# A two-layer encoder on one core: the listed expert blocks moved to the middle, VectorE's order in local attention, the first gather in column groups, and a shorter expert choice

## The chip, the cores and the metric

The kernel runs on one core of one Trainium2 chip. The time is the device time of one execution, in microseconds (us). Three executions of the kernel before took 1314.55, 1315.30 and 1315.99 us, so the median is 1315.3 us. One more execution was profiled. It took 1314.64 us, of which 1312.7 us lie between its first and its last instruction (the span).

The engines are named as in the profile. PE is TensorE, with PEld its weight loads. DVE is VectorE, ACT is ScalarE, POOL is GpSimd, and SP is SyncE, which issues nearly all transfers.

## The reference

Input x is 256 tokens by 1024 features, float32, and all the work is float32. Two layers run one after the other. Cut to what matters:

```
for l in range(2):
    h = rms_norm(x, norm_mix[l])
    dq, dk, dv, wq, wk, wv, gates = split(h @ w_in[l])      # w_in: 1024 x 4352
    o_diff = diff_attention(dq, dk, dv, ...)   # 4 heads, each the difference of two softmaxes
    o_win  = window_attention(wq, wk, wv, ...) # 8 query heads, 2 key heads, |i-j| <= 128, with a sink
    merged = sigmoid(g_d) * (o_diff @ P_d) + sigmoid(g_w) * (o_win @ P_w)
    x = x + merged @ w_out[l]
    t = rms_norm(x, norm_ffn[l])
    group  = argmax over 4 group logits of t            # top-1 group
    expert = the best 2 of the 8 experts of that group  # top-2, softmax weights
    x = x + sum over the 2 experts: weight * (silu(t @ w_gate[e]) * (t @ w_up[e])) @ w_down[e]
return rms_norm(x, norm_final)
```

There are 32 experts, each with three float32 matrices of 2 MB. An expert's weights are 6.29 MB, and a layer reads all 32 of them.

## The kernel before

**Stages of a layer.** First comes the mixing part: the projections, eight attention items, the merge, the output product and the router. After it come the 32 experts.

**Eight attention items.** Items 0 to 3 are the dense heads. Items 4 to 7 are the local ones, two query heads each. In item i, PE computes two tiles of gate products (L740 to L742), the scores of item i+1 (L779), the turned softmax weights of item i (L791) and the attention product (L810 for local items, and for two of them four transposes at L821). DVE's order for item i is: `weights` (L1511, L1512, L1524), which waits for ACT's exponentials; the low part of a gate weight tile (L1554); `logits_out` of item i+1 (L1493 to L1504); another low part (L1554); and then, for a local item, the low part of the attention output (L1622, and L1628 for two of them). L1622 waits for ACT's copy L1317. ACT does the exponentials (L1191, L1196), the gates' tanh (L1296), the high parts of gate weights (L1245), and the copies L1300 and L1317. These orders are written out by hand; no scheduler moves anything.

**The router.** PE transposes h (L713) into PSUM. For each of the two halves of the tokens, ACT copies the first four blocks (L1181) and DVE the other four (L1478). Products with the router weights give 40 logits per token (L943). `choose_group` and `choose_experts` on DVE (L1678 to L1697) find the best group, mask the other groups, and find two experts. PE counts ranks (L971 to L977), DVE builds the selection matrices (L1743), and `gather_first` (L986) fetches the tokens of expert 0, at most 32 rows, already transposed. Its 16 products have 128 columns of h as weights and 32 moving columns. ACT (L1361) and DVE (L1766) copy the result to SBUF.

**The experts.** Expert e has 32 slots. `expert_up` (L830) and `expert_down` (L842) put four column groups of 32 on the array at once. Weights live in three places of three matrices each; place 2 is the tile `late`. SP's list (L530 to L641) loads expert e+3 into the place of expert e: gate and up after `gu_done` of e, down after `down_done` of e. For expert 3, gate and up go in halves (L607), the first after half of expert 0's product (`gu_half`).

**Listed blocks.** Where more than 32 tokens choose an expert, the rest is done in extra rounds (`over_round`, L1062 on), each of which loads that expert's weights once more. Place `late` is kept free for it. The rounds run ahead of expert LISTED, which is 29. With none, SP skips the load. In this execution layer 1 has no such round and layer 2 has one, between experts 28 and 29.

**The end.** Expert 31's down matrix comes in two halves (L640, L641). `combine_last` adds its output, then the norm follows.

## Time and profile before

| | |
|---|---|
| median of three executions | 1315.3 us |
| the profiled execution, its span | 1314.64 us, 1312.7 us |
| PE, PEld, DVE, ACT busy | 74%, 52%, 34%, 24% of the span |
| granted clock of PE, mean | 0.896 |
| transfers | 473.49 MB, 361 GB/s over the span |

The page cuts the span into 40 slices of 32.8 us. Its line of GB/s stands at 426 to 428 in most slices of the expert stages and falls to between 129 and 192 in the mixing parts. Its chain of waits follows the execution back from the last instruction. An idle time in square brackets stands ahead of the instruction in whose row it is, with what ended it. A float32 product counts twice in the timeline's x. In a row of a stretch of time, busy time and count of each engine come first, then the granted clock (1.00 is 2.4 GHz), the busy share of the 16 transfer engines and GB/s.

### The profile page before, as it was taken

Reading aid. Unit: us, or ns where it says so; the run is one execution under the profiler, and the core shown is the slowest. Engines: PE = TensorE matmul, PEld = TensorE weight load, DVE = VectorE, ACT = ScalarE, POOL = GpSimd, SP = SyncE. Lnnn points to the kernel's source line nnn. Section 1 sums busy time; section 2 is a strip of 40 time slices with the busy share of each in tenths; the row PEclk is TensorE's granted clock in tenths of the full one; section 3 lists DMA queues with packets and bytes.
Section 4 is the critical chain, followed back from the end, with each engine's and each line's share of the span. In section 5 each row is a group of like instructions: output and inputs, shape, how many; then the busy total and the mean of one; then the engine's idle time right before and its main releaser. Section 6 shows DMA issues by size and latency. Waiting matters only on the chain.

```text
span 1312.7 us, 22248 instructions
## 1 busy us (share of the span) xinstructions
PE 974.4 (74%) x9854; PEld 687.1 (52%) x9854; DVE 450.1 (34%) x914; ACT 318.1 (24%) x697; POOL 13.3 (1%) x27
## 2 busy tenths in 40 slices
PE   7999999756666656557799999986566555666576
PEld 6998886433333323233499889853243323333343
DVE  5588673311122111211256867532211111112211
ACT  5477532100000001000345864311000100010002
POOL 1100000000000000000100000000000000000000
PEclk9999999988888888788999999998888878788879
DMA  9943378999999999999995354699999999999995
GB/s 334 370 183 140 134 284 368 426 427 427 426 427 427 427 427 427 427 427 424 391 371 193 129 178 192 267 427 426 428 426 427 427 428 426 428 427 427 427 426 222
DMA packets 57348, 473.49 MB, mean 361 GB/s; under 512 B 4137, under 2 KB 6245, under 8 KB 31520
## 3 DMA queue, kind: packets, MB, share of 16 engines
q1 hardware_dynamic: 55664, 466.45, 86.1%
q0 software_dynamic: 1584, 5.55, 1.4%
q8 instruction: 82, 1.34, 0.4%
q14 instruction: 18, 0.15, 0.0%
HBM read 470.91 MB, written 1.07 MB: 360 GB/s over the span
## 4 chain that ended last, share of the span: by engine, by line
DMA 51%; PE 39%; DVE 4%; ACT 4%; issue 1%; SPq 1%; DVEq 0%; ACTq 0%
DMA ring<-in_w_exp_up_dram 47%; PE psT L830 11%; DMA late<-in_w_exp_up_dram 3%; PE psT L842 2%; PE psT L740 2%; PE psT L741 2%; PE psT L742 2%; PE psA L740 1%; PE psA L923 1%; ACT h L1191 1%; PE psA L741 1%; PE psA L742 1%; PE psA L924 1%; PE psA L925 1%; PE psS L1000 1%
## 5 line engine op out<-in xcount | busy, mean ns | idle before, releaser
L1862 DVE TENSOR_TENSOR late<-moe,psT 128x128 f32<-128x128 f32 x64 | 23.9, 374 | 526.5 <-ACT moe L1414 526.5
L830 PE MATMUL psT<-ring,late 128*32 128x256 f32 x1408 | 110.3, 478 | 83.2 <-DMA ring<-in_w_exp_up_dram 75.0
L830 PE MATMUL psT<-ring,hT 128*32 128x256 f32 x1408 | 108.1, 475 | 78.2 <-DMA ring<-in_w_exp_up_dram 78.2
L1414 ACT ACTIVATE moe<-psT 128x128 f32<-128x128 f32 x64 | 17.8, 278 | 541.1 <-PE psT L830 541.1
L830 PEld LDWEIGHTS psT<-ring,late 128*32 128x32 f32 x1408 | 60.6, 136 | 132.1 <-issue 119.1
L830 PEld LDWEIGHTS psT<-ring,hT 128*32 128x32 f32 x1408 | 59.9, 135 | 123.5 <-issue 109.9
L842 PE MATMUL psT<-ring,late 128*32 128x256 f32 x1408 | 85.1, 382 | 39.8 <-DVE late L1864 27.6
L1424 ACT ACTIVATE hT<-psT 32x256 f32<-32x256 f32 x124 | 46.3, 373 | 209.2 <-PE psT L842 208.5
L1876 DVE COPY hT<-psT 32x256 f32<-32x256 f32 x124 | 52.6, 424 | 116.8 <-PE psT L842 116.0
L842 PEld LDWEIGHTS psT<-ring,late 128*32 128x32 f32 x1408 | 43.1, 109 | 83.9 <-DVE late L1864 49.3
L830 PE MATMUL psT<-late 128*32 128x256 f32 x640 | 47.6, 463 | 43.7 <-DMA late<-in_w_exp_up_dram 43.7
L830 PE MATMUL psT<-late,hT 128*32 128x256 f32 x640 | 50.2, 483 | 39.8 <-DMA late<-in_w_exp_up_dram 39.8
L740 PE MATMUL psA<-hT_hi_r,gate_hi_r 128*128 128x256 f32 x256 | 75.9, 296 | 2.5 <-DVE ring_r L1554 1.1
L741 PE MATMUL psA<-hT_r,gate_hi_r 128*128 128x256 f32 x256 | 73.0, 285 | 0.0
L742 PE MATMUL psA<-hT_hi_r,ring_r 128*128 128x256 f32 x256 | 72.6, 284 | 0.0
L1000 PEld LDWEIGHTS psS<-moe,h 128*128 128x128 f32 x512 | 58.4, 192 | 6.6 <-issue 6.6
L1000 PE MATMUL psS<-moe,h 128*128 128x128 f32 (+1 forms) x512 | 61.4, 278 | 0.0
L830 PEld LDWEIGHTS psT<-late 128*32 128x32 f32 x640 | 26.9, 132 | 64.5 <-issue 57.9
L830 PEld LDWEIGHTS psT<-late,hT 128*32 128x32 f32 x640 | 27.1, 138 | 62.0 <-issue 55.6
L740 PE MATMUL psT<-hT_hi_r,w_hi_r 128*128 128x256 f32 x208 | 59.1, 284 | 0.0
L741 PE MATMUL psT<-hT_r,w_hi_r 128*128 128x256 f32 x208 | 58.9, 283 | 0.0
L842 PE MATMUL psT<-late 128*32 128x256 f32 x672 | 40.6, 382 | 19.7 <-DVE late L1864 17.3
(362 smaller groups left out, 1729.3 us busy)
## 6 DMA issues: line engine op xcount, KB each, us to landing
ring<-in_w_exp_down_dram SPq DMA_DIRECT2D x44, 2048.0 KB, 39.3
ring<-in_w_exp_gate_dram SPq DMA_DIRECT2D x42, 2048.0 KB, 33.4
ring<-in_w_exp_up_dram SPq DMA_DIRECT2D x42, 2048.0 KB, 37.9
late<-in_w_exp_up_dram SPq DMA_DIRECT2D x21, 2048.0 KB, 38.2
late<-in_w_exp_gate_dram SPq DMA_DIRECT2D x21, 2048.0 KB, 33.6
late<-in_w_exp_down_dram SPq DMA_DIRECT2D x19, 2048.0 KB, 40.2
ring<-in_w_in_dram SPq DMA_DIRECT2D x16, 2048.0 KB, 23.5
ring<-in_w_out_dram SPq DMA_DIRECT2D x4, 2048.0 KB, 8.9
```

What stands on the lines that cost most here:

```text
L740: pe.matmul(acc, hi[:, k, :], h_hi[:, k, :], start=(k == 0), stop=False)
L741: pe.matmul(acc, hi[:, k, :], h_lo[:, k, :], start=False, stop=False)
L742: i = pe.matmul(acc, lo[:, k, :], h_hi[:, k, :], start=False, stop=(k == KD - 1))
L830: m = pe.matmul(psT[SLOTS * g:SLOTS * (g + 1), b, 0:2 * P], x_cols(k), gu[:, :, k, g * P:(g + 1) * P], start=(k == 0), stop=(k == KD - 1))
L842: m = pe.matmul(psT[SLOTS * g:SLOTS * (g + 1), b, S:2 * S], hidT[:, SLOTS * j:SLOTS * (j + 1)], dn[:, j, g * S:(g + 1) * S], start=(j == 0 ...
L923: pe.matmul(acc, hi[:, b, k, :], o_hi[:, k, :], start=(k == 0), stop=False)
L924: pe.matmul(acc, hi[:, b, k, :], o_lo[:, k, :], start=False, stop=False)
L1000: m = pe.matmul(psS[:, k // 4, k % 4 * P + first * SLOTS:(k % 4 + 1) * P], h[:, t, k * P:(k + 1) * P], sel[:, t, first:QUAD, :].rearrange( ...
L1414: act.activation(sg[:, :], psT[:, e % 2, 0:P], ACT.Silu).then_inc(sg_ready, 1)
L1424: m = act.activation(ys[SLOTS * j:SLOTS * (j + 1), g * S:(g + 1) * S], psT[SLOTS * g:SLOTS * (g + 1), e % 2, S:2 * S], ACT.Copy)
L1862: dve.tensor_tensor(hid_rows, by_row(sg[:, :]), by_row(psT[:, e % 2, P:2 * P]), ALU.mult).then_inc(hid_ready, 1)
L1876: m = dve.tensor_copy(ys[SLOTS * j:SLOTS * (j + 1), g * S:(g + 1) * S], psT[SLOTS * g:SLOTS * (g + 1), e % 2, S:2 * S])
```

## The change

1. Listed blocks go ahead of expert 17 (the 18th) where they stood ahead of expert 29. Places are counted anew from there: `(e - 17) % 3`. SP's list loads experts 17 and 18 into places 0 and 1, the listed block into `late`, then 19 into `late`, and goes on as before up to expert 31.
2. In local attention, DVE's low part of the output of item i-1 stands after `weights` and the first L1554 of item i.
3. `gather_first` takes the selection as weights and 256 columns of h as moving data, one column group for each of four blocks of 32 features: 8 products in place of 16. DVE turns the 32 by 32 blocks of the result into `first_xg`; ACT's share is gone.
4. Expert choice: the mask is one operation on the group comparison, and the two steps that added 1 to indices are gone. The group step keeps its four operations.
5. ACT copies all of the first token half of the router's transposes; DVE's copy L1478 of that half, ahead of its third output piece, is gone.
6. The norm ahead of the projections writes h in halves, and PE's transposes wait for one half at a time.

```
-LISTED = E - 3
+LISTED = 17
+LISTED_QUAD = LISTED // QUAD
 def place_of(e):
-    return e % PLACES if e < LISTED else e - LISTED
+    return (e if e < LISTED else e - LISTED) % PLACES
...
+                for i in range(3):
+                    expert(l, LISTED + 2, i)
+                for e in range(LISTED + PLACES, E):
+                    if e < E - 1:
+                        next_turn(e, e - PLACES)
+                        continue
...
                 def gather_first():
                     pe.wait_ge(h_scaled, l + 1)
                     pe.wait_ge(sel_ready, l * QUADS + 1)
-                    for k in range(KD):
-                        for t in range(TT):
-                            m = pe.matmul(psS[:, k // 4, k % 4 * P:k % 4 * P + SLOTS], h[:, t, k * P:(k + 1) * P],
-                                          sel[:, t, 0, :], start=(t == 0), stop=(t == TT - 1))
+                    for t in range(TT):
+                        for g in range(4):
+                            m = pe.matmul(psS[SLOTS * g:SLOTS * (g + 1), 0, 0:KD * SLOTS], sel[:, t, 0, :], group_of(h[:, t, :], g),
+                                          start=(t == 0), stop=(t == TT - 1))
+                    m.then_inc(first_psum, 1)
...
-                    dve.tensor_copy(xg[0][:, 4:8, 0:SLOTS], ...)
+                    dve.transpose(first_xg[:, :, :].rearrange("p k s -> p (k s)"), psS[:, 0, 0:KD * SLOTS]).then_inc(first_dve, 1)
...
                 for i in range(ITEMS):
                     weights(l, i, st)
                     if i:
                         gate_lo_weights(2 * i + 1)
+                    if i > DH:
+                        out_lo(i - 1)
                     if i + 1 < ITEMS:
                         logits_out(l, i + 1, st)
                         gate_lo_weights(2 * i + 2)
...
-                    st.then(dve.tensor_scalar(masked[:, t, :], tab[:, T_GROUP:T_GROUP + E], g_place[:, t:t + 1], NEG,
-                                              ALU.not_equal, ALU.mult))
-                    st.then_alone(dve.tensor_tensor(masked[:, t, :], masked[:, t, :], lg[:, t, RG:RW], ALU.add))
+                    st.then_alone(dve.scalar_tensor_tensor(
+                        masked[:, t, :].rearrange(by_group, g=GROUPS), g_other[:, t, :].unsqueeze(2).broadcast_to((P, GROUPS, PER_GROUP)),
+                        NEG, lg[:, t, RG:RW].rearrange(by_group, g=GROUPS), ALU.mult, ALU.add))
...
-                    st.then(dve.tensor_scalar(e_place[:, t, :], e_at[:, t, 0:2], 1.0, None, ALU.add))
...
-                for i in range(3):
-                    if i == 2:
-                        copy_hT(l, 0)
-                    add_piece(i)
-                for i in range(3, ADDS_MIX):
+                for i in range(ADDS_MIX):
                     add_piece(i)
```

DVE in items 6 and 7 of local attention, before (`sums`, `rec` and `h` are the softmax weights, `ring_r` a gate weight tile's low part, `mx` and `nmx` the maxima of the next item, `ow_lo_r` and `od_lo_r` the low parts of attention outputs):

```order
L1622 TENSOR_TENSOR ow_lo_r<-psO,ow_hi_r 128x256
L1628 TENSOR_TENSOR od_lo_r<-psO,od_hi_r 128x512
L1511 TENSOR_TENSOR sums<-sums,sinkexp 128x4
L1512 RECIPROCAL rec<-sums 128x4
L1524 TENSOR_TENSOR h<-h,rec 128x1024
L1554 TENSOR_TENSOR ring_r_50<-ring,gate_hi_r_62 128x8x128
L1493 SCALAR_TENSOR_TENSOR h<-psS,late 128x2x256 x2
```

And the same place now:

```order
L1521 TENSOR_TENSOR sums<-sums,sinkexp 128x4
L1522 RECIPROCAL rec<-sums 128x4
L1534 TENSOR_TENSOR h<-h,rec 128x1024
L1564 TENSOR_TENSOR ring_r_50<-ring,gate_hi_r_62 128x8x128
L1611 TENSOR_TENSOR ow_lo_r<-psO,ow_hi_r 128x256
L1616 TENSOR_TENSOR od_lo_r<-psO,od_hi_r 128x512
L1503 SCALAR_TENSOR_TENSOR h<-psS,late 128x2x256 x2
```

The two low parts moved from ahead of an item's softmax weights to behind its first gate tile.

PE around the first gather, before (L976 and L977 count ranks, L700 is warm-up work whose result nobody reads, L830 is expert 0's first product):

```order
L976 MATMUL psT<-mask,tab 128x32
L977 MATMUL psO<-mask,tab 1x32
L700 MATMUL psO<-tab 128x256 x2
L986 MATMUL psS<-moe,h 128x32 x16
L830 MATMUL psT<-ring,hT 32x256 x32
```

And now:

```order
L993 MATMUL psT<-mask,tab 128x32
L994 MATMUL psO<-mask,tab 1x32
L716 MATMUL psO<-tab 128x256 x2
L1007 MATMUL psS<-h,moe 32x256 x8
L847 MATMUL psT<-ring,late 32x256 x32
```

The gather is half as many products of eight times the moving columns, and expert 0 reads its tokens from `late`.

## Rows read from the trace of the kernel before

**Rows 1.** The page, chain that ended last, shares by engine and line.

```profile
DMA ring<-in_w_exp_up_dram 47%; PE psT L830 11%; DMA late<-in_w_exp_up_dram 3%; PE psT L842 2%; PE psT L740 2%; PE psT L741 2%; PE psT L742 2%; PE psA L740 1%; PE psA L923 1%; ACT h L1191 1%; PE psA L741 1%; PE psA L742 1%; PE psA L924 1%; PE psA L925 1%; PE psS L1000 1%
```

**Rows 2.** Stretches of time: PE, PEld, DVE, ACT, POOL, clock, transfer share, GB/s.

```profile
203.00:206.00 3.00, 3.00 (x32) 2.85 (x35) 0.29 (x2) 1.56 (x2) 0.00 (x0) 1.00 0.55 235
...
206.00:209.00 3.00, 3.00 (x64) 1.69 (x52) 1.87 (x11) 0.00 (x0) 0.00 (x0) 1.00 0.31 46
...
250.00:600.00 350.00, 213.62 (x2522) 122.66 (x2523) 62.77 (x155) 29.72 (x82) 0.00 (x0) 0.84 1.01 427
...
846.00:849.00 3.00, 3.00 (x40) 1.58 (x36) 0.87 (x4) 0.00 (x0) 0.00 (x0) 0.58 0.21 33
```

**Rows 3.** SP's issues in order of time, layer 1: the first half load.

```profile
207.60 0.33 SPq L607 DMA_DIRECT2D ring<-in_w_exp_gate_dram  x1
```

**Rows 4.** DVE in order of time (start, duration), items 6 and 7 of layer 1.

```profile
123.76 0.42 DVE L1622 TENSOR_TENSOR ow_lo_r<-psO,ow_hi_r 128x256 fp32r<-128x256 f32 x1 [1.82 <-ACT ow_hi_r L1317]
...
124.85 0.15 DVE L1511 TENSOR_TENSOR sums<-sums,sinkexp 128x4 f32<-128x4 f32 x1
...
135.55 0.15 DVE L1511 TENSOR_TENSOR sums<-sums,sinkexp 128x4 f32<-128x4 f32 x1
```

**Rows 5.** ACT in order of time, the last step of item 6's exponentials.

```profile
121.78 0.47 ACT L1196 ACTIVATE sinkexp<-nmx,sinks 128x2 f32<-128x2 f32 x2
```

**Rows 6.** PE in order of time, local items of layer 1.

```profile
115.82 1.09 PE L791 MATMUL psT<-tab,h 128*128 128x128 f32 x8 [0.40 <-DVE h L1524]
...
116.96 0.38 PE L740 MATMUL psA<-hT_hi_r,gate_hi_r 128*128 128x256 f32 x1
...
121.40 0.36 PE L740 MATMUL psA<-hT_hi_r,gate_hi_r 128*128 128x256 f32 x1
...
124.41 1.13 PE L779 MATMUL psS<-kdup,late 64*128 64x256 f32 x8
...
137.23 1.09 PE L791 MATMUL psT<-tab,h 128*128 128x128 f32 x8 [2.05 <-DVE h L1524]
...
143.94 0.39 PE L923 MATMUL psA<-od_hi_r,gate_hi_r 128*128 128x256 f32 x1
```

**Rows 7.** A stretch of time: the gate products of item 7, layer 1.

```profile
137.50:140.00 2.50, 2.46 (x16) 2.22 (x15) 0.81 (x1) 1.64 (x2) 0.00 (x0) 0.71 0.00 0
```

**Rows 8.** DVE in order of time, second expert choice of layer 1.

```profile
198.61 0.24 DVE L1686 TENSOR_SCALAR masked<-tab,g_place 128x32 f32<-128x32 f32 x1
...
199.86 0.17 DVE L1691 TENSOR_SCALAR e_place<-e_at 128x2 f32<-128x2 uint32 x1
```

**Rows 9.** PE in order of time, ranks and first gather of layer 1.

```profile
200.57 0.41 PE L976 MATMUL psT<-mask,tab 128*128 128x32 f32 x2 [0.33 <-DVE mask L1695]
...
202.02 3.65 PE L986 MATMUL psS<-moe,h 128*128 128x32 f32 x32
```

**Rows 10.** Groups by line and form: DVE's block transpose, DVE's copy from PSUM.

```profile
L1864 DVE STREAM_TRANSPOSE late<-late 128x128 f32<-128x128 f32 x64 | 20.0, 312 | 2.2
...
L1876 DVE COPY hT<-psT 32x256 f32<-32x256 f32 x124 | 52.6, 424 | 116.8 <-PE psT L842 116.0
```

**Rows 11.** PE in order of time, expert 31 of layer 1, then of layer 2.

```profile
637.50 5.02 PE L830 MATMUL psT<-late 128*32 128x256 f32 x64 [3.00 <-DMA late<-in_w_exp_up_dram]
...
643.67 1.93 PE L842 MATMUL psT<-late 128*32 128x256 f32 x32 [1.15 <-DVE late L1864]
...
1296.48 3.66 PE L830 MATMUL psT<-late 128*32 128x256 f32 x64
```

**Rows 12.** SP in order of time, expert 31's up matrix in layer 2.

```profile
1265.87 0.42 SPq L535 DMA_DIRECT2D late<-in_w_exp_up_dram  x1
```

**Rows 13.** The landing of that transfer, from its issue.

```profile
DMA to landing us min/median/max: 27.0/27.0/27.0
```

**Rows 14.** PE in order of time, expert 28 of layer 2.

```profile
1232.74 6.05 PE L830 MATMUL psT<-ring,late 128*32 128x256 f32 x64 [7.85 <-DMA ring<-in_w_exp_up_dram]
```

**Rows 15.** PE in order of time, layer 2's start: warm-up products.

```profile
647.70 3.72 PE L700 MATMUL psA<-tab 128*128 128x256 f32 x16
```

119 lines of the change are left out of this document (59 added, 60 removed).

## The prediction

> **What bounds the kernel now.** I read the page's chain of waits first. Half of it is waiting for expert weights, and the rest is mostly PE with some ACT and DVE [rows 1]. The reader is to see two kinds of time. In the expert stages transfers are the limit: over 350 us they move 427 GB/s at a busy share of 1.01 while PE is busy for 214 us of them [rows 2]. An expert's 6.29 MB then take 14.7 us, and a faster engine gains nothing there. In the mixing parts the chain goes over the engines, and what they save is saved.
>
> The seam between the two decides how much of a saving passes. In layer 1 the transfers queued by the mixing part end at about 204.65 us: the stretch from 203 moves 235 GB/s for 3 us, which is 1.65 us at full rate. The next one, half of expert 3, is issued at 207.60 [rows 3], and the stretch from 206 to 209 moves 46 GB/s [rows 2]. So transfers are idle for about 4.3 us, and layer 2 shows the same (33 GB/s from 846 to 849). Up to 4.3 us saved in the router and the first gather comes through whole; more would run into the queue. What is saved ahead of the output product shifts the queue as well and has no such cap.
>
> **Local attention.** DVE starts item 6's weights at 124.85 and item 7's at 135.55, a period of 10.70 us [rows 4]. ACT has finished item 6's exponentials at 121.78 + 0.47 = 122.25 [rows 5], so DVE is 2.6 us late. It waited 1.82 us for ACT's copy of the previous output, and then spent 124.85 - 123.76 = 1.09 us on low parts. In the new order the wait goes and the 1.09 us stay in the loop: 10.70 - 2.60 + 1.09 = 9.2 us.
>
> PE then is late next. Its work per item is 1.14 (turning the weights, 115.82 to 116.96), 4.44 (gate tile, attention, turned outputs, to 121.40), 3.01 (gate tile, to 124.41) and about 1.07 (scores), in all 9.66 us [rows 6]. So PE sets the pace. Item 5's turn waited 0.40 us for DVE and can begin at 115.42. Item 6's begins at 125.08, and item 7's, without new scores, at 125.08 + 9.66 - 1.07 = 133.67, where it was 137.23. After it come 1.14 + 3.0 + about 1.0 us, and the merge begins at 138.8 where it was 143.94. That is 5.1 us. Of these, 1.6 come from the clock: turn, gate tile and attention took 6.71 us there, at a granted clock of 0.71 [rows 7] after PE had idled 2.05 us [rows 6]. With no idle of that kind I expect 1.00. In layer 2 I take a little less: 10.0 us for both. Bounds for one layer: nothing, if the new wait replaces the old, and 2.88 us more than PE's sum allows cannot be had, so 5.3 at best.
>
> The moved low part waits for the same ACT copy. That copy was ready about 1.5 us behind the exponentials (122.25 to 123.76). Four operations now stand ahead, two of them of 1024 elements; a copy of 256 elements takes 0.42 us [rows 10], so the four take over 2 us and cover the wait. Queued behind it are the next item's scores and ACT's exponentials, and PE's attention product waits for the freed bank. That product stands 4.2 us behind the turn, later than the new place.
>
> **Expert choice.** Of the second choice, which alone is on the path, 0.24 and 0.17 us go [rows 8]; the mask operation has three operands now, and I add 0.05. PE waited 0.33 us for the mask [rows 9] and then has warm-up work, so I take 0.33 per layer, with 0.2 and 0.45 as bounds.
>
> **First gather.** It took 3.65 us from 202.02 [rows 9], and expert 0 followed at once. Now there are 8 products in column groups. Of that kind, 32 take 3.66 us [rows 11], so 8 take 0.92. Then DVE turns 256 columns from PSUM. The trace has the turn only for 128 columns from SBUF, 0.31, and the copy of 256 from PSUM, 0.42 [rows 10]. The bounds are 0.31 and twice 0.42; I take 0.45, nearest to the copy. With 0.2 for two hand-overs that is 1.57, a gain of 2.1 us, between 1.7 and 2.2. With the choice it is 2.4 per layer, under the 4.3 of the seam: 4.8 us.
>
> The group of 32 products in 3.66 us shows four column groups at work together, since a product of 256 columns alone shows 0.38 us in the same trace [rows 6]. The Trainium skill, TensorE: Matmul & The Clock Gate, section Packing small matmuls, says weight loads overlap running products only when their row group differs, and here all four share it. By that rule the 8 products would take 3.7 us, the stage would lose 0.65 us, and the kernel would gain 5.5 us less. The trace speaks against it.
>
> **Listed blocks.** Layer 2 moves the same bytes in both kernels. What changes is the end. Expert 31's up matrix landed at 1265.87 + 27.0 = 1292.87 [rows 12, 13], but PE came to it only at 1296.48 [rows 11], as the round between experts 28 and 29 had made it late. With the round in the middle, PE has the time of twelve experts to catch up. Then it starts 3.6 us earlier, as in layer 1, where it waited 3.00 us for the transfer. But after such a wait its product took 5.02 us, not 3.66, and the down product began 6.17 us after the start, against 4.8: 1.35 us are given back. I take 2.25 us, between 0.9 and 3.6. The transfer rate at the end is uneven, so the landing is no firm number. The Trainium skill, DMA: Bandwidth & Descriptors, section Queues, rings and completion order, says that completion is not in order of issue and hangs on the slowest engine; four experts of 14.7 us behind expert 28's up [rows 14] would land at 1291.5 us, 1.4 sooner, if all engines were even, and the gain would be that much more.
>
> Does the middle hold the transfers up? Behind expert 28's up the queue held its down (4.9 us), the block, 29 and 30, in all 49 us; the late place was free for 31 after 33.1 us (1232.74 to 1265.87) [rows 12, 14]. That leaves 16 us, and expert 16 stands to its round as 28 did. In layer 1, with no block, the late place stays empty for a while. After expert 15's up the queue holds 19.6 us of work and 17 is issued after one product, 6 us. I cost it at nothing.
>
> **The rest at nothing.** The norm in halves adds two small operations per layer; at the 0.15 us of the smallest [rows 4] that is 0.6 us in all at worst. It gains nothing, since PE's warm-up work lasts until the whole row is there: from 647.70 for 3.72 us [rows 15]. ACT's second copy hides behind PE's last two output pieces; uncovered it costs about 0.42 per layer [rows 10]. DVE's freed time there is not on the path. POOL's issues start half a row earlier and wait for nothing new.
>
> **Sum.** 10.0 + 4.8 + 2.25 = 17.05 us. The profiled execution took 1314.64, so 1297.6; the median stands 0.66 higher: 1298.3 us.
>
> **Rivals.**
> - The moved low part stalls in its new place, or ACT becomes the bound, so that half of the attention gain is lost: 5 us, 1303.3. For it speaks that the new loop (9.2) and PE's sum (9.66) are close; against it the cover counted above.
> - Column groups serialize: 1298.3 + 5.5 = 1303.8. Rows 11 speak against.
> - The clock and the landing fall well. Layer 2's first expert ran at a clock of 0.58 [rows 2]; 3 us at full clock instead would give 1.2. Expert 31 at full clock gives 1.35. Together: 1295.8.
> - Slower: the streams lose a place. If SP's list, held at the block's release (layer 2) or at expert 15's product (layer 1), lets the queue drain for as long as one expert, each layer pays 14.7 us: 1298.3 + 29.4 = 1327.7. It decides from the point at which the margins above are used up, 16 and 13.6 us, and turns the sign when the idle passes 17 us in all. Against it stands the end of layer 1, where the same list with an empty place ran without idle.
>
> **How the numbers follow.** Forecast 0.60, its own range 1296.5 to 1301. Stall in attention 0.15, serial columns 0.04, clock and landing 0.15, slower by a drained queue 0.04, anything else 0.02. The range 1294.5 to 1304 holds all but the slower cases and some of the tails. About 0.2% (2.6 us) is what a measurement tells from no change: faster 0.94, within 0.02, slower 0.04.
>
> **What would show it.** DVE's waits for L1317's copy in items 5 to 7 gone or under 0.5 us, a period near 9.7 us, PE without idle ahead of item 7's turn, and its clock at 1.00 up to the merge. The first gather to expert 0's start in 1.6 us, with 8 products at about 0.11 us each. Transfers idle about 2 us at the seam. In layer 2 expert 31's product waits for its transfer and starts 3.6 us earlier against the first half load. A stretch in the middle below 420 GB/s would prove the drained queue; a gather above 3 us the serial columns; a period of 10.7 the stall.

## The result

The changed kernel took 1293.24 us (median of 4 runs, 1293.09 to 1294.3), the kernel before 1314.94 us beside it (1314.55 to 1315.99). The ratio is 0.9829, 95% interval 0.9815 to 0.9842: 1.7% faster, 21.7 us. The forecast was 1298.3 us with a range of 1294.5 to 1304.0, so the sign was right and the gain too small: the time lies 1.3 us below the range. A second measurement on another chip (e13 below) gave 0.9828, 0.9812 to 0.9844.

The profiled execution of the changed kernel took 1293.3 us, its span 1291.3. From its page, the span, PE's row, and the shares of the chain that ended last:

```profile
span 1291.3 us, 22176 instructions
...
PE 967.1 (75%) x9822; PEld 679.6 (53%) x9822; DVE 448.5 (35%) x908; ACT 318.7 (25%) x697; POOL 13.9 (1%) x27
...
DMA 51%; PE 43%; ACT 2%; DVE 2%; issue 1%; SPq 1%; DVEq 0%; ACTq 0%
DMA late<-in_w_exp_up_dram 26%; DMA ring<-in_w_exp_up_dram 24%; PE psT L847 11%; PE psT L859 2%; PE psA L757 2%; PE psT L757 2%; PE psT L758 2%; PE psT L759 2%; PE psA L758 2%; PE psA L759 2%; PE psS L1020 1%; PE psA L940 1%; PE psA L941 1%; PE psA L942 1%; PE psS L796 1%
```

The chain is of the same kind as before: half of it is transfers of expert weights. Their two kinds have other shares: up matrices into `late` 26% and into the other two places 24%, where [rows 1] have 3% and 47%.

**Local attention.** PE in order of time, items 5 to 7 of layer 1, the answer to [rows 6]. L808 turns an item's weights, L757 begins a gate tile, L796 the next scores, L940 the merge:

```profile
115.27 1.09 PE L808 MATMUL psT<-tab,h 128*128 128x128 f32 x8
116.12 0.36 PE L757 MATMUL psA<-hT_hi_r,gate_hi_r 128*128 128x256 f32 x1
...
120.54 0.37 PE L757 MATMUL psA<-hT_hi_r,gate_hi_r 128*128 128x256 f32 x1
...
123.55 1.14 PE L796 MATMUL psS<-kdup,late 64*128 64x256 f32 x8
124.61 1.09 PE L808 MATMUL psT<-tab,h 128*128 128x128 f32 x8
...
132.81 0.38 PE L808 MATMUL psT<-tab,h 128*128 128x128 f32 x2
...
137.62 0.39 PE L940 MATMUL psA<-od_hi_r,gate_hi_r 128*128 128x256 f32 x1
```

No row has a wait any more; PE sets the pace at 9.34 us per item (115.27 to 124.61), where it was 10.70. The merge begins at 137.62, not at 143.94. DVE, the answer to [rows 4]:

```profile
121.07 0.16 DVE L1521 TENSOR_TENSOR sums<-sums,sinkexp 128x4 f32<-128x4 f32 x1 [0.34 <-ACT sinkexp L1218]
123.76 0.41 DVE L1611 TENSOR_TENSOR ow_lo_r<-psO,ow_hi_r 128x256 fp32r<-128x256 f32 x1
...
130.19 0.16 DVE L1521 TENSOR_TENSOR sums<-sums,sinkexp 128x4 f32<-128x4 f32 x1 [1.22 <-ACT sinkexp L1218]
```

The low part (L1611) has lost its wait of 1.82 us. DVE now waits for ACT's exponentials, 0.34 and 1.22 us, and that costs nothing, since PE is the later one.

**Expert choice and first gather.** PE, then DVE, then SP in order of time, layer 1:

```profile
195.13 1.07 PE L1007 MATMUL psS<-h,moe 128*32 128x256 f32 x16
196.77 3.66 PE L847 MATMUL psT<-ring,late 128*32 128x256 f32 x64 [0.57 <-DVE late L1777]
```

```profile
196.27 0.45 DVE L1777 STREAM_TRANSPOSE late<-psS 128x256 f32<-128x256 f32 x1 [1.40 <-PE psS L1007]
```

```profile
198.77 0.33 SPq L614 DMA_DIRECT2D ring<-in_w_exp_gate_dram  x1
```

The gather's 8 products take 1.07 us (16 entries, two to a product), the block transpose of 256 columns from PSUM 0.45, and expert 0's product starts 1.64 us behind the gather's start, where it was 3.58 (205.60 - 202.02, the second in [rows 9]). The first half load is issued at 198.77, 8.83 us earlier than in [rows 3]; 6.3 of them come from attention. The stretches at the seam, layer 1 and then layer 2, answer to [rows 2]:

```profile
197.00:200.00 3.00, 3.00 (x60) 1.81 (x56) 1.62 (x8) 0.00 (x0) 0.00 (x0) 1.00 0.51 183
200.00:203.00 3.00, 3.00 (x32) 2.64 (x24) 0.69 (x2) 0.77 (x2) 0.00 (x0) 1.00 0.92 341
828.00:831.00 3.00, 3.00 (x58) 1.64 (x48) 1.13 (x6) 0.07 (x1) 0.00 (x0) 1.00 0.50 120
```

In layer 2 the clock is 1.00 where it was 0.58. The two stretches of layer 1 move 1.57 MB in 6 us, which at 427 GB/s is 3.7 us of transfers, so they are idle for about 2.3 us; those of [rows 2] leave 4.0 by the same working.

**The listed blocks and the end.** The round stands in the middle of layer 2 now. PE around it: its gather (L1090), the listed block's product (1059.15), the next expert's (1078.91):

```profile
1051.14 6.77 PE L1090 MATMUL psS<-kdup,h 128*128 128x32 f32 x32 [3.61 <-DVE kdup L1825]
...
1059.15 6.58 PE L847 MATMUL psT<-late,kdup 128*32 128x256 f32 x64 [0.81 <-ACT wv L1395]
...
1078.91 5.25 PE L847 MATMUL psT<-ring,hT 128*32 128x256 f32 x64 [2.53 <-issue]
```

The transfers run through it at full rate (share 1.01, 427 GB/s over 120 us):

```profile
1000.00:1120.00 120.00, 83.25 (x902) 47.86 (x895) 23.66 (x56) 11.55 (x32) 0.00 (x0) 0.82 1.01 427
```

Expert 31 in layer 2, PE, then the issue of its up matrix, then the times from issue to landing of two transfers, its gate matrix (the least) and its up matrix (the most), answers to [rows 11 to 13]:

```profile
1273.62 5.18 PE L847 MATMUL psT<-late 128*32 128x256 f32 x64 [3.03 <-DMA late<-in_w_exp_up_dram]
1279.94 1.93 PE L859 MATMUL psT<-late 128*32 128x256 f32 x32 [1.14 <-DVE late L1874]
```

```profile
1234.80 0.43 SPq L542 DMA_DIRECT2D late<-in_w_exp_up_dram  x1
```

```profile
DMA to landing us min/median/max: 34.1/36.4/38.7
```

PE now waits 3.03 us for the transfer, which lands at 1234.80 + 38.7 = 1273.5.

### The profile page after: what moved, and what is told of

The parts are those of the page before. It is cut to its first block, busy times and chain, and to the rows that moved or that the text cites. A ratio compares the mean times of both kernels' runs of the same rounds, so it can differ in the third digit from the quotient of the medians.

```text
span 1291.3 us, 22176 instructions
## 1 busy us (share of the span) xinstructions
PE 967.1 (75%) x9822; PEld 679.6 (53%) x9822; DVE 448.5 (35%) x908; ACT 318.7 (25%) x697; POOL 13.9 (1%) x27
## 3 DMA queue, kind: packets, MB, share of 16 engines
HBM read 470.91 MB, written 1.07 MB: 365 GB/s over the span
## 4 chain that ended last, share of the span: by engine, by line
DMA 51%; PE 43%; ACT 2%; DVE 2%; issue 1%; SPq 1%; DVEq 0%; ACTq 0%
DMA late<-in_w_exp_up_dram 26%; DMA ring<-in_w_exp_up_dram 24%; PE psT L847 11%; PE psT L859 2%; PE psA L757 2%; PE psT L757 2%; PE psT L758 2%; PE psT L759 2%; PE psA L758 2%; PE psA L759 2%; PE psS L1020 1%; PE psA L940 1%; PE psA L941 1%; PE psA L942 1%; PE psS L796 1%
## 5 line engine op out<-in xcount | busy, mean ns | idle before, releaser
L847 PE MATMUL psT<-ring,hT 128*32 128x256 f32 x1280 | 101.7, 487 | 81.1 <-DMA ring<-in_w_exp_up_dram 72.9
L847 PEld LDWEIGHTS psT<-ring,late 128*32 128x32 f32 x1536 | 63.2, 130 | 122.4 <-issue 104.2
L847 PEld LDWEIGHTS psT<-ring,hT 128*32 128x32 f32 x1280 | 54.8, 139 | 127.4 <-issue 115.5
L847 PE MATMUL psT<-late 128*32 128x256 f32 x640 | 53.3, 505 | 51.9 <-DMA late<-in_w_exp_up_dram 51.9
L859 PEld LDWEIGHTS psT<-ring,late 128*32 128x32 f32 x1408 | 43.1, 109 | 83.1 <-DVE late L1874 51.0
L757 PE MATMUL psA<-hT_hi_r,gate_hi_r 128*128 128x256 f32 x256 | 74.4, 291 | 2.3 <-DVE ring_r L1564 1.1
L757 PE MATMUL psT<-hT_hi_r,w_hi_r 128*128 128x256 f32 x208 | 59.1, 284 | 0.0
L859 PE MATMUL psT<-late 128*32 128x256 f32 x672 | 40.6, 382 | 19.5 <-DVE late L1874 18.3
## 6 DMA issues: line engine op xcount, KB each, us to landing
ring<-in_w_exp_down_dram SPq DMA_DIRECT2D x44, 2048.0 KB, 38.7
```

The costliest lines, as they stand in the source:

```text
L757: pe.matmul(acc, hi[:, k, :], h_hi[:, k, :], start=(k == 0), stop=False)
L847: m = pe.matmul(psT[SLOTS * g:SLOTS * (g + 1), b, 0:2 * P], x_cols(k), gu[:, :, k, g * P:(g + 1) * P], start=(k == 0), stop=(k == KD - 1))
L859: m = pe.matmul(psT[SLOTS * g:SLOTS * (g + 1), b, S:2 * S], hidT[:, SLOTS * j:SLOTS * (j + 1)], dn[:, j, g * S:(g + 1) * S], start=(j == 0 ...
```

## One table for all profiles

A single time of this kernel hides where it comes from, and the times of the kernel before differ: 1312.8 to 1317.8 us on the chips of the experiments. So each profile was cut at marks that every kernel has, and the same stretch compared over all of them. In us; "half" is the issue of the first half load of expert 3 (of its first quarter in e11 and e12), "L2" the first product of layer 2. The clock of four places is shown as the time of what runs there: from item 7's turn to the merge (5.17 at full clock in the old order, 6.4 to 6.7 when it falls), and expert 0's product (3.66, or 5 to 5.4).

| profile | to merge 1 | merge to half | half to L2 | L2 to merge 2 | merge to half | half to end | turn to merge, layers 1, 2 | expert 0, layers 1, 2 |
|---|---|---|---|---|---|---|---|---|
| before | 143.94 | 63.66 | 446.78 | 128.38 | 64.76 | 465.18 | 6.71, 6.43 | 3.66, 5.35 |
| e7 before again | 142.30 | 64.88 | 446.90 | 127.12 | 65.26 | 468.54 | 5.17, 5.17 | 5.35, 5.29 |
| e1 attention | 137.63 | 63.64 | 447.05 | 122.46 | 65.07 | 468.55 | 4.81, 4.81 | 3.66, 5.35 |
| e2 listed | 142.31 | 63.65 | 446.39 | 128.42 | 63.64 | 460.59 | 5.16, 6.46 | 3.66, 3.66 |
| e3 gather | 142.34 | 61.81 | 446.90 | 128.68 | 61.80 | 463.87 | 5.17, 6.69 | 3.66, 3.66 |
| e4 choice | 143.74 | 63.15 | 446.90 | 128.49 | 63.18 | 467.04 | 5.17, 6.53 | 3.66, 3.66 |
| e5 rest | 142.37 | 63.49 | 446.48 | 128.44 | 64.62 | 464.10 | 5.17, 6.45 | 3.66, 5.35 |
| e9 unlisted | 137.62 | 61.16 | 447.88 | 122.45 | 61.16 | 471.53 | 4.81, 4.81 | 3.66, 3.66 |
| after | 137.62 | 61.15 | 446.79 | 122.44 | 61.20 | 462.10 | 4.81, 4.81 | 3.66, 3.66 |
| e13 after again | 137.61 | 61.19 | 445.00 | 122.44 | 61.18 | 462.08 | 4.81, 4.81 | 3.66, 3.66 |
| e10 split last | 137.58 | 61.16 | 444.39 | 122.46 | 61.18 | 460.53 | 4.81, 4.81 | 3.66, 3.66 |
| e14 split last | 137.57 | 61.14 | 444.75 | 122.44 | 61.16 | 461.54 | 4.81, 4.81 | 3.66, 3.66 |
| e6 warm turn | 143.92 | 63.64 | 448.69 | 127.16 | 65.28 | 468.31 | 4.80, 4.81 | 3.66, 5.05 |
| e8 warm last | 137.62 | 61.17 | 447.58 | 122.44 | 61.15 | 462.64 | 4.81, 4.81 | 3.66, 3.66 |
| e11 seam | 139.21 | 60.26 | 446.34 | 122.45 | 60.32 | 463.42 | 4.81, 4.80 | 3.66, 3.66 |
| e12 both | 137.75 | 60.27 | 447.19 | 122.46 | 60.29 | 462.44 | 4.81, 4.81 | 3.66, 3.66 |
| e15 old gather | 138.96 | 63.03 | 447.37 | 122.43 | 62.99 | 463.42 | 4.81, 4.81 | 3.66, 3.66 |

Four merges of layer 1 come 1.3 to 1.6 us later than those of their kind (e4, e6, e11, e15). In these four profiles the granted clock of the first 20 us is 0.91, in the other thirteen 1.00. So the start of the kernel is one more place that differs from one execution to the next, and none of the edits touches it.

## The experiments

### One part at a time

Five kernels are the kernel before with one part of the change each; together they are all of it. What each edit is can be read in the diff above; only its core is repeated.

**e1, the order of VectorE's work alone.**

```diff
                 for i in range(ITEMS):
                     weights(l, i, st)
                     if i:
                         gate_lo_weights(2 * i + 1)
+                    if i > DH:
+                        out_lo(i - 1)
```

> The kernel before with the low part of each local output moved behind the next item's weights, and nothing else. Theory (the moved low part is the whole of what the mixing parts gained): 6.2 us in layer 1 and 5.8 to 5.9 in layer 2, so 12.0 us in all, a time of about 1303; the merge of layer 1 begins at about 137.8, and the gate tile behind a local turn starts 0.85 us after the turn, not 1.14, as it no longer waits for VectorE's low weights. Rival (the working of the prediction was right and some of the 12 us belong to the norm halves or the copies): 10.0 us, a time of about 1305, merge at 138.8. In both the router and gather parts keep their times, and layer 2's first expert product stays at its clock of about 0.6.

Measured: 1306.15 us beside 1315.47, ratio 0.9922 (0.9908 to 0.9937), 10.3 us. The marks say 12: the merges begin at 137.63 and 122.46, to 0.02 us the times of the full change, so this part is the whole of what the mixing parts gained. The median's interval, 8.3 to 12.1 us, leaves the 12 at its edge, and the table says why. In layer 1 the clock behind item 7's idle time had fallen in the profile of the kernel before, and in none of the other five profiles with the old order (5.16 to 5.17). Against their merge at 142.30 to 142.37 the gain there is 4.7 us, not 6.3. With 5.9 in layer 2 that is 10.6, near the median. The rival's 10.0 lies near it too, but by luck: its sum books the fallen clock of layer 1 and takes PE's work per item too long. The profiled execution itself also lost 3.4 us behind the last half load (468.55 against 465.18), in a stretch that this edit does not touch; e9 comes back to it.

Why 6.3 and not the 5.1 of the forecast? The weight loads of the kernel before, between item 5's turn and its gate tile:

```profile
116.96 0.19 PEld L740 LDWEIGHTS psA<-hT_hi_r,gate_hi_r 128*128 128x128 f32 x1 [0.28 <-DVE ring_r L1554]
```

The 1.14 us that the forecast read as the time of a turn [rows 6] hold a wait of 0.28 for DVE's low weights (`ring_r`). In the new order DVE has them ready, and the gate tile follows 0.85 us behind the turn (115.27 to 116.12 in the first fence of the result).

**e2, the listed blocks alone.**

```diff
-LISTED = E - 3
+LISTED = 17
```

> The kernel before with the listed blocks between the 17th and 18th expert, and nothing else. Theory (the end of layer 2 is set by the landing of expert 31's up matrix, whose transfer starts with the place it goes to, and all 3.1 us seen in the full change are this part's): 3.1 us, a time of about 1312, expert 31's product waits about 3 us for the transfer. Rival (only the catching-up of TensorE counts, and the rest came from transfers that moved less unevenly because the seam was tighter): 2.2 us, about 1312.8. No stretch of the middle of layer 2 below 420 GB/s in either.

Measured: 1310.98 us, ratio 0.9970 (0.9958 to 0.9982), 3.9 us; in the profile the stretch from the last half load to the end is 4.6 us shorter, of which 1.5 come from the clock: expert 31's product took 3.66 us here, and 5.18 in the full change behind the same wait. PE waits 3.01 us for expert 31's transfer as expected:

```profile
1288.86 0.42 PE L842 MATMUL psT<-late 128*32 128x256 f32 x4 [3.01 <-DMA late<-in_w_exp_up_dram]
```

That is 444.45 us behind the half load, 4.5 earlier than the 448.96 of the kernel before (1296.48 in [rows 11], less its half load at 847.52, the sum of the table's first five columns). The median lies above both numbers expected, but its interval, 2.4 to 5.5 us, still holds the 3.1 of the theory.

**e3, the first gather alone.**

```diff
-                    for k in range(KD):
-                        for t in range(TT):
-                            m = pe.matmul(psS[:, k // 4, k % 4 * P:k % 4 * P + SLOTS], h[:, t, k * P:(k + 1) * P],
-                                          sel[:, t, 0, :], start=(t == 0), stop=(t == TT - 1))
+                    for t in range(TT):
+                        for g in range(4):
+                            m = pe.matmul(psS[SLOTS * g:SLOTS * (g + 1), 0, 0:KD * SLOTS], sel[:, t, 0, :], group_of(h[:, t, :], g),
+                                          start=(t == 0), stop=(t == TT - 1))
```

> The kernel before with the first gather in column groups and the block transpose, and nothing else. Theory (each layer saves 2.1 us, and layer 2's first expert product keeps its low clock): 4.2 us, a time of about 1310.7. Rival (the shorter gather leaves less of TensorE's sparse work ahead of the expert, so layer 2's first product runs at full clock as in the full change, 1.1 to 1.2 us more): 5.4 us, about 1309.5. Column groups one after the other would show as 8 products in 3 us or more.

Measured: 1308.68 us, ratio 0.9957 (0.9942 to 0.9972), 5.6 us. From merge to half load it is 61.81 in both layers: 1.84 us less than the 63.65 of a layer whose clock stayed up, and 2.95 less than the 64.76 of layer 2 before. So in the profile the number of the rival came out; the median's interval, 3.7 to 7.6 us, holds the 4.2 of the theory as well. Whether the rival's reason holds is left to e15.

**e4, the shorter choice alone.**

```diff
-                    st.then(dve.tensor_scalar(masked[:, t, :], tab[:, T_GROUP:T_GROUP + E], g_place[:, t:t + 1], NEG,
-                                              ALU.not_equal, ALU.mult))
-                    st.then_alone(dve.tensor_tensor(masked[:, t, :], masked[:, t, :], lg[:, t, RG:RW], ALU.add))
+                    st.then_alone(dve.scalar_tensor_tensor(
+                        masked[:, t, :].rearrange(by_group, g=GROUPS), g_other[:, t, :].unsqueeze(2).broadcast_to((P, GROUPS, PER_GROUP)),
+                        NEG, lg[:, t, RG:RW].rearrange(by_group, g=GROUPS), ALU.mult, ALU.add))
```

> The kernel before with the shorter expert choice, and nothing else. Theory: 0.33 us per layer as TensorE's wait for the mask goes, 0.7 in all, a time of about 1314.2. Rival (the shorter choice also lets layer 2's first product run at full clock): 1.8 us, about 1313.1. Second rival (ScalarE's scaled rows or VectorE's selection, not the mask, end last ahead of the gather): no gain, 1314.9.

Measured: 1314.61 us, ratio 0.9996 (0.9985 to 1.0007), which alone would say nothing. The marks say 0.50 and 0.47 us less than 63.65 per layer, a little over the 0.33 expected. DVE's operation with three operands and PE's ranks in this kernel, the answers to [rows 8 and 9]:

```profile
198.37 0.19 DVE L1688 SCALAR_TENSOR_TENSOR masked<-g_other,lg 128x32 f32<-128x32 f32 x1
```

```profile
199.85 0.41 PE L976 MATMUL psT<-mask,tab 128*128 128x32 f32 x2
```

The operation takes 0.19 us, no more than the addition it replaces, so nothing had to be added for its third operand; PE no longer waits for the mask. From the start of the mask operation to that of L1695, the last step ahead of the ranks, DVE took 1.71 us before (198.61 to 200.32) and takes 1.23 now (198.37 to 199.60): 0.48 less, and the marks show all of it.

**e5, the norm in halves and ScalarE's second copy.**

> The kernel before with the norm in halves and with ScalarE making both copies of the first token tile, and nothing else. Theory (these cost and gain nothing beyond 0.1 us at the start, and the router part keeps its 19.5 us from the issue of expert 1's up matrix to the half load): no change within 0.5 us. Rival (the router part of the full change was 17.04 us long, 0.18 more than the gather's 1.84 and the choice's 0.46 explain, and this part gave it): 0.4 us faster in all, and 19.3 us for that part.

Measured: 1315.31 us beside 1316.09, ratio 0.9996 (0.9985 to 1.0006). From merge to half load 63.49, 0.16 less than 63.65: the rival's reading is right, and its gain is too small for a time to show. The parts of this stretch now add up: 1.84 + 0.48 + 0.16 = 2.48 us, and 63.65 - 61.16 = 2.49. The medians add up as well: the five ratios make 1.6% together, the full change has 1.7%.

### What the clock does by itself

**e7, the kernel before once more.**

> The kernel before once more, for its profile. Theory (whether the clock falls behind the same idle time differs from one execution to the next): the start of item 7's turn and its idle time of 2.05 us as before, within 0.1, but the time from the turn to the merge in layer 1 either 5.2 or 6.7 us, layer 2's first expert product either 3.7 or 5.3 us, and expert 31's product in layer 2 between 447 and 452.5 us behind the half load. Rival (the clock in these places belongs to the kernel): 6.7, 5.3 and 449.0 again.

Measured: 1314.70 us (1312.18 to 1317.71), and a profile of 1315.0 us of span. PE around the last turn of layer 1, and the clock behind it:

```profile
137.13 0.44 PE L791 MATMUL psT<-tab,h 128*128 128x128 f32 x2 [2.04 <-DVE h L1524]
```

```profile
142.30 0.39 PE L923 MATMUL psA<-od_hi_r,gate_hi_r 128*128 128x256 f32 x1
```

```profile
137.50:140.00 2.50, 2.46 (x21) 2.22 (x20) 0.71 (x1) 1.74 (x2) 0.00 (x0) 1.00 0.00 0
```

Put beside [rows 6 and 7]: the same idle time (2.04 us, and 2.05 there), the same 2.46 us of busy PE in the stretch, but 21 matmuls where there were 16, at 1.00 where it was 0.71. From the turn to the merge it took 1.54 us less (5.17, not 6.71), and the program is the same. In the same execution the clock fell in a place where it had stayed up, expert 0's product in layer 1:

```profile
204.00:207.00 3.00, 3.00 (x37) 1.58 (x40) 2.16 (x11) 0.00 (x0) 0.00 (x0) 0.58 0.00 0
```

So the clock behind a short idle time is a matter of the execution. Of the six profiles with the old order of attention without warm-up work, it fell behind item 7's idle time in one in layer 1 and in five in layer 2. The Trainium skill, TensorE: Matmul & The Clock Gate, section What's actually happening, says that one and the same kernel shows a different number of slow products at its start from run to run. The table agrees: the first 20 us had a clock of 0.91 in four of seventeen profiles and 1.00 in the rest.

**e6, warm-up work ahead of the last turn.** The kernel before with:

```diff
                             if i + 1 < ITEMS:
                                 scores(l, i + 1)
+                            else:
+                                pe.wait_ge(scores_read, l * ITEMS + ITEMS)
+                                keep_warm(psS[:, 0, :], 6)
                             turn_weights(l, i)
```

> The kernel before, with six warm-up products put into TensorE's idle time ahead of the last local item's turned weights, so that it idles 0.4 us there and not 2.05. No wait is shortened. Theory (the fallen clock behind that idle is a cost of its own, beside the waits): from the turn to the merge 5.2 us in both layers; layer 2 gains 1.3 to 1.5 us each time, layer 1 only in executions in which the clock fell (one of four profiles without the new order), so 1.3 to 2.0 us in the median. Rival (the clock falls there for another reason than TensorE's idle time): still 6.4 to 6.7 us behind the turn in layer 2 and no gain. Rival (the products delay the turn): a loss of up to 0.5 us.

Measured: 1313.23 us beside 1316.09, ratio 0.9985 (0.9969 to 1.0001). Layer 2 from its first product to the merge: 127.16, 1.2 to 1.5 less than in the profiles with a fallen clock, and the 127.12 of e7, whose clock stayed up. The stretch behind the turn, in this kernel and then in the kernel before:

```profile
778.00:781.00 3.00, 3.00 (x25) 2.87 (x24) 1.30 (x2) 1.32 (x2) 0.00 (x0) 1.00 0.00 0
```

```profile
778.00:781.00 3.00, 3.00 (x19) 3.00 (x18) 1.11 (x1) 2.81 (x3) 0.00 (x0) 0.62 0.03 5
```

With the idle time filled, the clock stayed up in both layers of this profile, which speaks against the first rival. It is one profile, though, and without warm-up work the clock stayed up in layer 2 in one of six, so it is not shown. The second rival holds in part: six warm-up products took 2.75 us, not 1.7, as each is carried out as two matmuls of 0.23 us, and the turn came 0.4 us late. The median's interval reaches 1, so no gain is shown by the times.

**e8, warm-up work ahead of expert 31's product.** The changed kernel with:

```diff
                         combine_three()
+                        keep_warm(psA[:, 1, :], 9)
```

> The changed kernel, with nine warm-up products put into TensorE's wait for expert 31's up matrix in both layers. Theory (the product there takes 5.0 to 5.3 us, not 3.66, only because TensorE idled 3.0 us): 3.66 us in both layers, 1.5 us per layer, 3.0 in all, a ratio to the kernel before of 0.981. Rival (the down matrix, not the product, is late by then): the product is shorter, but the down product waits for its transfer and the gain is under 1 us.

Measured: 1293.42 us, ratio 0.9826 (0.9810 to 0.9842): no gain over the change. PE in layer 1:

```profile
626.79 4.05 PE L716 MATMUL psA<-tab 128*128 128x256 f32 x18
630.77 3.66 PE L847 MATMUL psT<-late 128*32 128x256 f32 x64
```

The product has its 3.66 us, as the theory says, but the warm-up took 4.05 us where the wait was 3.0, and in layer 2 the product starts 446.4 us behind the half load, 2.0 later than in the change. Of these, 0.8 come from the warm-up work, which outlasts the wait, and 1.2 from an execution in which PE reached the combine ahead of it later (1268.86, 438.9 us behind the half load, where the change has 437.7). Together they took the gain of 1.5 back. The matrix had landed 2.2 us before the product began, so nine products were too many, the same mistake in size as in e6; the rival about the down matrix did not show.

### The end of layer 2

**e9, the change with the listed blocks back in their old place.**

> The changed kernel with the listed blocks back between experts 28 and 29 (all other parts of the change kept). Six profiles with the blocks there show expert 31's product in layer 2 at 447.7 to 452.4 us behind the half load, as TensorE is still catching up, and three with them in the middle at 444.4 to 446.4, when its matrix lands. Theory (the blocks' old place costs 3.3 to 8 us, less 1.5 where the product then runs at full clock, and a different amount in each execution with the clock of the products around the round): 4 to 5 us slower than the change in the median, a ratio to the kernel before of 0.986, and a wider spread. Rival (the end is worth what the prediction said): 2.25 us, 0.9845, with the spread of the change.

Measured: 1297.89 us (1295.85 to 1303.75) beside 1315.37, ratio 0.9862 (0.9843 to 0.9881): 4.6 us slower than the change, the theory's number, with a spread of 7.9 us over four executions where the change has 3.6 over five (e13). The interval's end, 0.9843, does not shut out the rival's 0.9845. PE from the round to expert 31 in its profile, a late one:

```profile
1228.43 7.04 PE L1078 MATMUL psS<-kdup,h 128*128 128x32 f32 x32 [3.25 <-DVE kdup L1813]
...
1247.60 6.33 PE L1095 MATMUL psA<-gain_ffn,wv 32*128 32x512 f32 x8 [1.75 <-ACT gain_ffn L1388]
1261.22 5.75 PE L835 MATMUL psT<-ring,late 128*32 128x256 f32 x64 [7.29 <-issue]
...
1285.59 3.66 PE L835 MATMUL psT<-late 128*32 128x256 f32 x64
```

The same rows in the kernel before:

```profile
1247.53 6.74 PE L1070 MATMUL psS<-kdup,h 128*128 128x32 f32 x32 [3.24 <-DVE kdup L1815]
...
1265.28 4.49 PE L1087 MATMUL psA<-gain_ffn,wv 32*128 32x512 f32 x8 [1.75 <-ACT gain_ffn L1384]
1271.55 4.97 PE L830 MATMUL psT<-ring,late 128*32 128x256 f32 x50 [1.79 <-issue]
1276.81 1.06 PE L830 MATMUL psT<-ring,late 128*32 128x256 f32 x14 [0.29 <-issue]
```

In this place the seven profiles with the blocks near the end differ most: from the half load to the end they take 463.87 to 471.53 us, and the four with the blocks in the middle 460.59 to 463.42. The times alone do not show it, as e2 has a spread of 6.5 us over six executions and the kernel before beside it 4.4 over 24. The round's gather has 32 products of 32 columns, 3.65 us at full clock [rows 9], and took 6.3 to 7.0 here; the combine behind it 4.49 or 6.33; and ahead of the next product PE sat 1.8 or 7.3 us on "issue", that is, on nothing that the profile shows. (In eight of the seventeen profiles these 1.6 to 1.8 us are put down to DVE's addition to `x`, so the shortest of them is probably that wait; what is above it has no releaser.) With the round near the end all of it is on the path: expert 31's product starts 447.7 to 455.3 us behind the half load in the seven profiles with the old place and without warm-up work. In the middle the same costs occur (6.77, 5.81 and 2.53 us in the changed kernel) and a dozen experts of waiting for transfers hide them: 444.3 to 445.6 us in the four profiles with the blocks in the middle and no edit at the end or the seam (the change twice, e2, e15). The landing itself did not move: expert 31's up matrix lands 444.2 to 445.7 us behind the half load in the seven profiles with the old place, and 444.2 to 445.5 in these four.

**e10 and e14, expert 31's product in two passes.** The changed kernel with:

```diff
+            def last_up(x_cols, gu, b, arrives, loaded):
+
+                for i in range(2):
+                    pe.wait_ge(arrives[i], loaded)
+                    for k in range(KD):
+                        for g in range(4):
+                            m = pe.matmul(psT[SLOTS * g:SLOTS * (g + 1), b, i * P:(i + 1) * P], x_cols(k),
+                                          gu[:, i, k, g * P:(g + 1) * P], start=(k == 0), stop=(k == KD - 1))
+                return m
...
-                    pe.wait_ge(arrives[0], loaded)
-                    pe.wait_ge(arrives[1], loaded)
+                    if e < E - 1:
+                        pe.wait_ge(arrives[0], loaded)
+                        pe.wait_ge(arrives[1], loaded)
```

> The changed kernel, with expert 31's product in two passes: the gate matrix as soon as it is there, and the up matrix when that lands. In the changed kernel the gate landed 5.0 us ahead of the up matrix, and TensorE was free 3.0 us ahead of it. Theory (each layer's end hangs on that landing): behind it 1.8 us of products at full clock where it was 5.2, then the down product waits for its second half, 5 us behind the up matrix; 2.4 us per layer, 4.8 in all, a ratio to the kernel before of 0.979. Rival (products of 128 columns take as long as those of 256): 3.7 us behind the landing, 1.5 per layer, 0.9807. Rival (TensorE's clock falls in the wait between the two passes): 1.5 per layer too.

Measured: 1290.23 us, ratio 0.9818 (0.9802 to 0.9835). PE at the end of layer 2:

```profile
1268.87 1.95 PE L859 MATMUL psT<-late 128*32 128x128 f32 x64
1271.86 1.95 PE L859 MATMUL psT<-late 128*32 128x128 f32 x64 [1.03 <-DMA late<-in_w_exp_up_dram]
1274.96 1.07 PE L869 MATMUL psT<-late 128*32 128x256 f32 x16 [1.15 <-DVE late L1888]
1276.76 1.07 PE L869 MATMUL psT<-late 128*32 128x256 f32 x16 [0.73 <-DMA late<-in_w_exp_down_dram]
```

The gate's pass (1268.87) lies ahead of the landing, only 1.95 us come behind it, and then the down matrix is late by 0.73 us, all as the theory has it. The marks give 2.4 us in layer 1 and 1.6 in layer 2, where this execution's transfer landed later against the half load. The products of 128 columns take about half the time (1.95 us a pass, 3.66 for the whole), and the clock stays up. The ratio, set against that of the change measured on another chip, said less; so both ran again side by side.

> The changed kernel once more. Theory (in it no clock falls but the one behind the wait for expert 31's up matrix): expert 0's product 3.66 us in both layers, from item 7's turn to the merge 4.8 us in both, expert 31's product in layer 2 at 444.4 to 444.6 us behind the half load; a ratio of 0.983. Rival (its clock comes and goes as in the kernel before): one of the first two is 1.5 us longer.

> The changed kernel with expert 31's product in two passes, on the same chip as the change. The first profile of it was 4.4 us shorter than that of the change, 2.4 us in each layer's end. Theory: 3 to 5 us faster than e13, a ratio to the kernel before of 0.980. Rival (the first median, 0.9818, is what it is worth): 1.5 us.

Measured: the change 1293.37 us (ratio 0.9828, 0.9812 to 0.9844), the split 1290.10 us (0.9796, 0.9781 to 0.9810), beside 1316.91. That is 3.3 us less than the change, at the low end of the 3 to 5 expected. It is the fastest kernel of this study. In e13 the clock stayed up at expert 0 and attention, as the theory says, but it also stayed up behind one of the two waits at the end (layer 1, 3.00 us of idle time, then a product of 3.66 us), for which the table has 445.00. Where this happens the split gains less, which may be why its median gain is under 4.8; no run counts how often it does.

### The seam

**e11, the first load of expert 3 in three pieces.** The changed kernel with:

```diff
-                for half in range(2):
-                    sp.wait_ge((gu_half, gu_done)[half], (l + 1, l * E + 1)[half])
+                for step in range(3):
+                    sp.wait_ge((gu_quarter, gu_half, gu_done)[step], (l + 1, l + 1, l * E + 1)[step])
                     for i in range(2):
-                        k = slice(half * KD // 2, (half + 1) * KD // 2)
+                        k = slice(*((0, 2), (2, 4), (4, KD))[step])
```

> The changed kernel, with the first load of expert 3 in three pieces: the first quarter of its gate and up matrices is issued after a quarter of expert 0's product, the second after half, the rest after all of it. Theory (transfers idle at the seam in each layer until this load, and what is issued earlier moves all of the stream): 0.9 us per layer, 1.8 in all, a ratio of 0.9815. Rival (the smaller pieces move at a lower rate or the two issues more on the queue delay the next ones): no gain, 0.9829.

Measured: 1293.26 us, ratio 0.9832 (0.9817 to 0.9847): the rival, no gain. The load is issued 0.9 us earlier against expert 0's product, yet expert 31's up matrix of layer 1, for which PE waits in both kernels, lands no earlier against that product: 630.02 - 198.34 = 431.7 us behind its start, and in the changed kernel 628.41 - 196.77 = 431.6. The stretches at the seam in this kernel:

```profile
199.00:202.00 3.00, 3.00 (x57) 1.63 (x49) 1.26 (x6) 0.00 (x0) 0.00 (x0) 1.00 0.64 179
202.00:205.00 3.00, 3.00 (x28) 3.00 (x28) 0.69 (x2) 0.77 (x2) 0.00 (x0) 1.00 0.95 300
```

and in the changed kernel:

```profile
199.00:202.00 3.00, 3.00 (x42) 2.24 (x35) 0.69 (x2) 0.28 (x1) 0.00 (x0) 1.00 0.72 227
202.00:205.00 3.00, 3.00 (x35) 2.57 (x37) 0.79 (x3) 0.88 (x2) 0.00 (x0) 1.00 1.01 421
```

The queues are busy at a share of 0.95 and move 300 GB/s, where 1.01 moved 421. Expert 0's product starts 1.57 us later in this kernel, so these stretches are not at the same point of the work. At the same point, 4 to 7 us behind that start, it is 317 GB/s at 0.95 and 404 at 0.99: the small pieces, of 512 KB, cost more of the engines' time for each byte than those of 1024 KB. Earlier and slower came out even. That the size of the pieces is the reason is read from these rows; no run took it apart.

**e12, both edits.**

> The changed kernel with both edits, the split product of expert 31 and the first load of expert 3 in three pieces. Theory (they lie at the two ends of one stream of transfers and add up): 6.6 us less than the change, a ratio to the kernel before of 0.978, about 1287 us. Rival (one of them is eaten by the other's limit): the better of the two alone.

Measured: 1291.88 us, ratio 0.9816 (0.9801 to 0.9831): by the ratio the better of the two alone (e10, 0.9818), as the rival says; its median is 1.7 us above e10's. The 0.978 of the theory is shut out.

### Does the old gather let the clock fall?

**e15, the change with the old first gather.**

> The changed kernel with the old first gather (32 products of 32 columns in a row, 3.65 us, and copies by two engines), all other parts kept. Theory (TensorE's clock falls behind the old gather in most executions): expert 0's product in layer 2 takes 5.0 to 5.4 us and the stage loses 1.8 + 1.8 for the gathers and 1.2 for the clock, 4.8 us slower than the change, a ratio of 0.9865. Rival (the fall came from what stood ahead of the gather): 3.66 us for the product and 3.7 us slower, 0.9857.

Measured: 1299.01 us, ratio 0.9866 (0.9849 to 0.9883), 5.6 us slower than e13. In its profile the merge to half stretch is 63.03 and 62.99, so 1.84 us longer per layer, and expert 0's product has 3.66 us in both layers. This profile speaks for the rival; the median is nearer the theory, and its interval holds both numbers. Over all profiles, expert 0's product of layer 2 ran at the low clock in five of eight with the old gather and in none of nine with the new one; in layer 1 in one of eight and none of nine. That the new gather keeps the clock up is likely by this count, and not shown: one profile per kernel is too few for something that comes and goes.

## Why the prediction was too low in its gain

The sum was 17.05 us; the two profiles differ by 21.3. All terms that missed did so on the same side, but for the first gather.

- **Local attention, 10.0 us forecast, 12.2 measured in the profiles** (6.3 and 5.9; the profile of e1 gives the same, its median 10.3). The wait went, PE became the bound, DVE's wait moved to the exponentials where it costs nothing, and the clock came back, as said. The failed step is PE's sum of 9.66 us per item: its term of 1.14 for the turn was a start-to-start time that held a wait of 0.28 us for the low weights. The period is 9.34. Three such steps come before the merge and were 0.32, 0.39 and 0.32 shorter than in the forecast, and item 5's turn began 0.15 earlier, so the merge came 1.2 us ahead of the forecast 138.8; the wait is 0.28 of each step. The bound "5.3 at best" rested on the same term and was passed with 6.3; its 2.88 us come from no row. The 1.6 us booked for the clock in layer 1 were right for the profile and wrong as a rule: the profiles with the old order have them in one of six there and in five of six in layer 2. So the nearness of 10.0 to the median of e1 is luck, two errors that cancel.
- **The moved low part stalls**, the rival of 0.15: it did not. L1611 shows no wait in items 5 to 7.
- **Expert choice, 0.33 per layer forecast, 0.48 measured.** Two terms are mis-sized: the 0.05 added for the third operand (that operation takes 0.19 us, as the addition did), and the cap at PE's wait of 0.33. The ranks began 0.52 us earlier against the merge (56.11 us behind it in e4, 56.63 before), more than the profile shows as their wait.
- **First gather, 2.1 forecast, 1.84 measured.** The 8 products took 1.07 us for 0.92, the transpose 0.45 as taken. Column groups work side by side, and the rival of 0.04 falls. The Trainium skill, TensorE: Matmul & The Clock Gate, section Packing small matmuls, says that weight loads overlap running products only when the row group differs; the forecast made 3.7 us of it without showing how. With all four groups on the same rows the trace has 1.07 us, so the measurement decides against it for this pattern.
- **The clock of layer 2's first expert**, put among the rivals at 1.2 us, came true for this profile: from merge to half load layer 2 of the kernel before has 64.76 and layer 1 63.66, 1.1 us less. It should have stood in the sum with the share of executions in which it falls. The forecast put it together with full clock at expert 31 at 0.15; only the first came (5.18 us in layer 2 for expert 31), and its cause is open (e15).
- **The rest at nothing**: 0.16 us per layer gained, from the second tile's copy and norm (e5). No cost, as said.
- **The end of layer 2, 2.25 us forecast, 3.1 in the profiles, 3.9 to 4.6 in the medians** (e2, e9). The start moved by 4.5 us against the half load, not by 3.6, as the transfer landed 444.3 us behind it (1273.5 - 829.2), where it had been 445.35 (1292.87 - 847.52); 1.5 of them went to the clock, near the 1.35 booked. The landing 1.0 us sooner is luck and no effect of the change: e3, e4, e5 and e9 have the blocks in the old place and land at 444.2 to 444.3. What the forecast missed is the spread of the start: it took one profile's 448.96 us for the kernel's, and that was an early one, the third of seven that reach from 447.7 to 455.3.
- **The drained queue**, the rival on the slower side: transfers kept 427 GB/s through the round.
- **Seam**: the idle time of 4.3 us per layer is 4.0 by its own rows; the saving stayed under both.
- **Median and profile**: 0.66 us were added for the distance of the two in the kernel before. That was the median of three executions; with the fourth it is 1314.94, a distance of 0.3, and in the changed kernel it is nothing.

Together: 2.2 (attention) + 1.25 (from merge to half load in both layers, the clock of layer 2's first expert in it) + 0.85 (the end) + 0.7 (median and profile) is the 5.0 us by which 1298.3 lay above the median. That is the split between two profiles. By the medians of the parts the same miss stands elsewhere: 0.3 in attention (10.3), 1.8 in router and gather (e3, e4 and e5 together 6.6, not 4.8), 1.7 or more in the listed blocks (3.9 in e2). In either the range was built from one case at a time, and several small misses of one sign left it.

## What to carry to other kernels

A start-to-start time on a critical engine is an upper bound of its work, and not the work: look at the weight loads between the two starts for a short wait before such times are summed into the "next bound". Work with a time that varies from run to run (a conditional round, sparse products behind an idle time) belongs where a queue of transfers hides it, and not ahead of the end, and its worth there is the mean of its spread and not what one profile shows. Where an operand arrives in two transfers, products that need only the first can run while the second is under way.
